# Two-layer encoder step: the feed-forward block reordered into an up phase and a down phase, both in seven-product form

## Chip, cores and metric

One core of one Trainium2 chip runs the whole program. The metric is the device time of one execution in microseconds (us); lower is better. The kernel before was run three times: 3388.15, 3389.70 and 3393.11 us.

## What is computed

The reference is one inference step of two layers over 1,152 tokens (a prompt of 1,024 and 8 samples of 16). Only the end of each layer is touched by the change:

```python
x = x + jnp.einsum('blc,cd->bld', o, lp['w_out'])
f, new_fconv = _convffn(_rmsnorm(x, lp['norm2_g']), past['fconv'],
                        lp['ffn_w_up'], lp['ffn_conv_w'], lp['ffn_w_down'])
x = x + f

def _convffn(h, buf, w_up, conv_w, w_down):
    a = jnp.einsum('bld,df->blf', h, w_up)          # 1024 -> 2 * 2816
    a, buf_new = _causal_dwconv(a, buf, conv_w)     # width 3, per channel
    gate, up = jnp.split(a, 2, axis=-1)
    return jnp.einsum('blf,fd->bld', jax.nn.silu(gate) * up, w_down), buf_new
```

All of it is in float32. On the chip each float32 product is made of three products of rounded parts: weight-high by activation-high, weight-high by activation-low, weight-low by activation-high.

## The kernel before

**Layout.** Channels lie on the 128 partitions, tokens along the free dimension (`TOK` = 1152). The residual `x` has 8 tiles of 128 channels (`KD`), and each half of the hidden width has 22 tiles (`FF_TILES`). A block of tokens is 384 wide (`NB` = 3 blocks), a half is 576 (`HALF`). `h_split` (`h2`) holds the high and low part of the gained input.

**Engines.** TensorE (PE) multiplies. ScalarE (ACT) rounds weights and activations to their high part (`w_high`, L257; `hi`, L280), copies sums out of PSUM (`keep_sums`, L2483) and does the silu (`gate`, L2478). GpSimd (POOL) subtracts to get the weights' low part (`w_low`, L266; `lo`, L302 and L2302), forms sums of weight blocks (`weight_sums`, L2292), adds kept sums to `x` (`add_sums`, L2412) and copies the convolution's states. VectorE (DVE) scales what leaves PSUM by the norm factor into `ffn_row` (`take`, L2580), convolves with three taps (`convolve`, L2601, in two halves per later tap), multiplies gate and up (`product`, L2623), and adds to `x` (`mix_adds`, L2663; `add`, L2687). SyncE (SP) issues all weight loads in order (`w_load`, L240), two raw slots deep. Every engine runs its own list in order and meets the others only at semaphores.

**Order.** `ffn_tiles` (L88) writes the order by hand and every engine walks it. For each group of four up tiles (gate and up of two hidden tiles), two "mix" tiles of the group before are put in between. An up tile is 3 token blocks x 8 channel tiles x 3 products, each 384 columns wide: 72 matmuls. A mix tile is a part of the down projection in Strassen's form: a 2x2 block product with 7 block products in place of 8, of sums of weight blocks (`A11` to `S4`) with sums of activation blocks (`B11` to `T4`), 14 steps of 6 matmuls, each 288 columns wide: 84 matmuls. The sums are made by `sums_early`, `lows_early`, `sums_late` and `lows_late` (L2631 to L2655). There are 44 up tiles, 18 mix tiles and 4 plain down tiles in a layer.

```python
for q in range(parts):
    mixes = [("mix", q - 1, h) for h in range(2)] if 1 <= q < parts - 1 else []
    for i in range(4):
        tiles.append(("up", 4 * q + i, (i % 2) * FF_TILES + 2 * q + i // 2))
        if mixes and i in (1, 2):
            tiles.append(mixes[i - 1])
tiles += [("down", t // 2, t) for t in range(2 * parts - 4, 2 * parts)]
```

**Around it.** `norm_out_stage` (L1985) projects with `w_out`, adds to `x` and prepares the norm; its SP list loads the first four up tiles. `x` stays in on-chip memory throughout the feed-forward stage (`ffn_stages`, L2181). `invert` (L2574) and three square roots on ACT make the norm factors at the start of the stage, and the last down tiles overlap the next norm.

## Time and profile before

| what | value |
|---|---|
| median of three executions | 3389.7 us (3388.15 to 3393.11) |
| span of the profiled execution, first to last instruction | 3371.8 us |
| median less that span | 17.9 us |
| feed-forward stage of layer 0, 869.0 to 1691.6 us | 822.6 us, PE busy 817.2 us |
| feed-forward stage of layer 1, 2523.5 to about 3345 us | the same length |

Which of the three executions was profiled is not told, so the span is compared with their median. The time is the whole execution; the span runs from its first to its last instruction. "Busy" of PE is the union of its matmuls. A matmul's own duration includes its way through the array, so neighbours overlap and the distance of their starts is what counts. In the rows, `L277 PE MATMUL` is line 277 on PE, `out<-in` are names of buffers, `xN` is a count, and a value in brackets is idle time ahead of the instruction with what ended it.

### The profile page before, as it was taken

To read this page: it belongs to the slowest core of one execution; us is meant where nothing else is said; L and a number is where in the kernel's file an instruction comes from. 1 tells how busy PE (TensorE), PEld (TensorE's weight loads), DVE (VectorE), ACT (ScalarE), POOL (GpSimd) and SP (SyncE) were. 2 spreads that over 40 slices of the span, in tenths; PEclk is the share of its full clock that TensorE was granted. 3 is DMA by queue.
4 is the path that set the end of the run, shared out by engine and by line. 5 is a ranking of instruction groups with operands and counts; after the bars stand their busy time and mean duration, and the time that the engine had idled before them with its cause. 6 is when DMAs were issued, how large, how long until landed. Compare 5 with 4: busy or idle time off the path is not lost. (4 is left out here: it accounts for less than half of the span.)

```text
span 3371.8 us, 58772 instructions
## 1 busy us (share of the span) xinstructions
PE 3176.0 (94%) x24374; PEld 2981.0 (88%) x24374; DVE 2225.2 (66%) x3577; ACT 1072.1 (32%) x1899; POOL 1343.1 (40%) x1142
## 2 busy tenths in 40 slices
PE   7999997889999999999989999979899999999997
PEld 5988975779999999999988898648799999999996
DVE  5496564563677776777766855546528767777777
ACT  3244244243222222222233432532432222222222
POOL 3222110214356666655342212002244666556643
PEclk9999998799999999999999999979999999999998
DMA  5733231201111111111155312320010111111111
GB/s 188 197 109 106 87 114 45 83 18 39 36 45 38 45 45 44 51 38 45 43 182 163 105 70 89 108 111 9 30 42 32 44 45 50 39 44 38 44 52 66
DMA packets 128624, 234.24 MB, mean 69 GB/s; under 512 B 34084, under 2 KB 84516, under 8 KB 125288
## 3 DMA queue, kind: packets, MB, share of 16 engines
q1 hardware_dynamic: 126280, 227.35, 20.8%
q8 instruction: 193, 3.16, 0.4%
q10 hardware_dynamic: 2080, 3.15, 0.3%
q14 instruction: 71, 0.58, 0.1%
HBM read 173.54 MB, written 54.43 MB: 68 GB/s over the span
## 5 line engine op out<-in xcount | busy, mean ns | idle before, releaser
L277 PE MATMUL PS<-h_split,w_split 128*128 128x384 f32 x3072 | 1057.6, 344 | 21.6 <-PEq L204 9.5
L279 PE MATMUL PS<-h_split,w_split 128*128 128x384 f32 x3072 | 1040.9, 339 | 0.0
L278 PE MATMUL PS<-h_split,w_split 128*128 128x384 f32 x3072 | 1037.8, 338 | 0.0
L277 PEld LDWEIGHTS PS<-h_split,w_split 128*128 128x128 f32 x3072 | 586.3, 191 | 41.2 <-issue 16.0
L272 POOL TENSOR_TENSOR w_split<-w_full,w_split 128x1024 fp32r<-128x1024 f32 (+1 forms) x156 | 384.0, 2463 | 529.4 <-ACT w_split L264 529.4
L278 PEld LDWEIGHTS PS<-h_split,w_split 128*128 128x128 f32 x3072 | 578.7, 188 | 2.4
L279 PEld LDWEIGHTS PS<-h_split,w_split 128*128 128x128 f32 x3072 | 578.7, 188 | 0.0
L264 ACT CAST w_split<-w_full 128x1024 fp32r<-128x1024 f32 (+1 forms) x158 | 165.9, 1052 | 696.9 <-PE PS L279 454.5
L2677 DVE TENSOR_TENSOR x<-x,PS 128x576 f32<-128x576 f32 x360 | 271.5, 754 | 150.0 <-PE PS L2365 137.0
L2363 PE MATMUL PS<-ffn_act_mixed,mix_high 128*128 128x288 f32 x1008 | 299.6, 297 | 6.3 <-POOL mix_low L2311 6.3
L2364 PE MATMUL PS<-ffn_act_mixed,mix_high 128*128 128x288 f32 x1008 | 300.8, 298 | 0.0
L2365 PE MATMUL PS<-ffn_act_mixed,mix_low 128*128 128x288 f32 x1008 | 299.5, 297 | 0.0
L2420 POOL TENSOR_TENSOR x<-x,kept_sum 128x576 f32<-128x576 f32 x144 | 204.0, 1428 | 49.2 <-ACT kept_sum L2491 35.2
L2614 DVE SCALAR_TENSOR_TENSOR ffn_up<-ffn_row,par,ffn_up 128x584 f32<-128x584 f32 x176 | 215.3, 1261 | 3.0
L2363 PEld LDWEIGHTS PS<-ffn_act_mixed,mix_high 128*128 128x128 f32 x1008 | 190.3, 189 | 12.0 <-POOL mix_low L2311 12.0
L2364 PEld LDWEIGHTS PS<-ffn_act_mixed,mix_high 128*128 128x128 f32 x1008 | 189.5, 188 | 0.0
L2365 PEld LDWEIGHTS PS<-ffn_act_mixed,mix_low 128*128 128x128 f32 x1008 | 189.4, 188 | 0.0
L2614 DVE SCALAR_TENSOR_TENSOR ffn_gate<-ffn_row,par,ffn_gate 128x584 f32<-128x584 f32 x176 | 178.6, 1055 | 3.1
L2595 DVE TENSOR_TENSOR ffn_row<-PS,square_sums 128x256 f32<-128x256 f32 x88 | 37.1, 422 | 191.2 <-PE PS L279 191.2
L277 PE MATMUL PS<-o_hi,w_split 128*128 128x384 f32 x384 | 131.8, 343 | 5.5 <-DVE o_lo L1045 3.5
L1473 ACT ACTIVATE diff_P<-PS,diff_stat 128x128 f32<-128x128 f32 (+7 forms) x128 | 95.7, 748 | 128.4 <-DVE diff_stat L1397 128.2
L279 PE MATMUL PS<-o_hi,w_split 128*128 128x384 f32 x384 | 129.5, 337 | 0.0
(441 smaller groups left out, 5895.9 us busy)
## 6 DMA issues: line engine op xcount, KB each, us to landing
w_full<-in_w_up SPq DMA_DIRECT2D x88, 512.0 KB, 3.2
w_full<-in_w_down SPq DMA_DIRECT2D x44, 512.0 KB, 3.3
w_full<-in_w_in SPq DMA_DIRECT2D x40, 512.0 KB, 3.4
kq_keep<-split_rows SPq DMA_DIRECT2D x128, 128.0 KB, 2.4
kq_row<-kq_keep SPq DMA_DIRECT2D x32, 512.0 KB, 4.1
x<-x_keep SPq DMA_DIRECT2D x2, 4608.0 KB, 17.2
w_full<-in_w_out SPq DMA_DIRECT2D x16, 512.0 KB, 3.4
gdn_y<-y_keep SPq DMA_DIRECT2D x2, 3456.0 KB, 11.2
```

Source lines behind the costliest of these rows:

```text
L264: act.copy(ws[:, slot_of(n), 0, 0:w], wf[:, n % WSLOTS, 0:w]).then_inc(w_hid, 1)
L272: pool.tensor_tensor(ws[:, slot_of(n), 1, 0:w], wf[:, n % WSLOTS, 0:w], ws[:, slot_of(n), 0, 0:w].bitcast(F32), ALU.subtract).then_inc(w_l ...
L277: pe.matmul(out, w_hi, a_hi, start=first, stop=False)
L278: pe.matmul(out, w_hi, a_lo, start=False, stop=False)
L279: return pe.matmul(out, w_lo, a_hi, start=False, stop=last)
L1473: act.activation(Pb[:, v % 2, c, 0:n], S(c)[:, 0:n], ACT.Exp, bias=stat[:, 0, v, c:c + 1], accum_out=stat[:, 1, v, c:c + 1]).then_inc(p_do ...
L2363: pe.matmul(out, w_hi, a7[:, 0, b, cols], start=fresh, stop=False, skip_group_check=True)
L2364: pe.matmul(out, w_hi, a7[:, 1, b, cols], start=False, stop=False, skip_group_check=True)
L2365: mm = pe.matmul(out, w_lo, a7[:, 0, b, cols], start=False, stop=True, skip_group_check=True)
L2420: pool.tensor_tensor(xs, xs, kept_sum[(M_SUMS * k + i) % 3][:, :], ALU.add).then_inc(sad, 1)
L2614: ins = dve.scalar_tensor_tensor(out=acc[:, a:b], in0=row[:, tap + a:tap + b], scalar=w(tap), in1=acc[:, a:b], op0=ALU.mult, op1=ALU.add)
L2677: dve.tensor_tensor(xs, xs, mixed_out(s), ALU.add).then_inc(added, 1)
```

## The change

The stage is split into an up phase and a down phase.

- **Up phase.** The first 2 hidden tiles are made plainly (4 up tiles of 72 matmuls). The other 20 are made in 20 pairs: gate tile and up tile together, 4+4 channel tiles, 576+576 tokens, as a 2x2 block product with 7 products (`MOVING`, each 2 x 4 x 3 = 24 matmuls of 288 columns), so 168 matmuls in a pair. The sums `T1` to `T4` of the input halves are formed once, at the start of the stage, in the place of `x` and of the hidden buffers.
- **x spilled.** `x` is written to device memory tile by tile in the stage before (`spill`), scaled in place by the norm's gain (`scale`), turned into the sums, and read back at the end of the up phase (`load_x`).
- **Activations in device memory.** Each hidden tile is stored (`store_act`) and loaded again in the down phase.
- **Down phase.** Three groups of 6 hidden tiles, 4 pairs in a group (12 pairs), each 7 products of 2 x 3 x 3 = 18 matmuls of 288 columns, so 126 in a pair. Ahead of each group ("border": pairs 19, 23 and 27, counted from 0) seven moving operands of 1,728 elements per partition are replaced: loaded, summed, rounded and subtracted. 4 hidden tiles remain for two plain passes as before.
- **Weights.** Blocks of 128x512 (up) or 128x384 (down), 4 raw blocks, 4 sums and 7 low parts in a pair, each in one buffer, so the block of product i is replaced once product i of the pair before is done.
- **Moved work.** The first tap and the state copies go to ACT. Sums kept out of PSUM are joined by DVE (`join`) and then scaled into the row or added to `x` (`add_kept`).

```diff
 def ffn_tiles():
-    parts = FF_TILES // 2
-    tiles = []
-    for q in range(parts):
...
-    tiles += [("down", t // 2, t) for t in range(2 * parts - 4, 2 * parts)]
-    return tiles, 4 * parts
+    tiles = [("up", c, (c % 2) * FF_TILES + c // 2) for c in range(4)]
+    tiles += [("down", t // 2, t) for t in range(FF_TILES - 4, FF_TILES)]
+    return tiles
...
-                    for n in range(OUT_W + 4, FFN_W + 4):
-                        w_load(sp, l, n)
+                    def spill(n):
+                        sp.wait_ge(added, NB * (n + 1))
+                        sp.dma_start(x_keep[:, n, :], x[:, n, :]).then_inc(x_spilled, 16)
+                    for n in range(KD):
+                        w_load(sp, l, OUT_W + 4 + n)
+                        if n >= 1:
+                            spill(n - 1)
+                    spill(KD - 1)
...
+            UPS = FF_TILES - PLAIN
+            PAIRS = UPS + HK * GROUPS
+            BORDERS = tuple(UPS - 1 + HK * g for g in range(GROUPS))
+            MOVING = (B11, T1, T2, B22, T3, B21, T4)
+            BANK_OF = ("x", "z", "x", "z", "x", "y", "x")
...
+                    for s in range(PAIRS):
+                        for i, t in enumerate(MOVING):
+                            pe.wait_ge(blo, 7 * s + i + 1)
...
+                            elif i in (2, 3, 4):
+                                pe.wait_ge(kcp, 3 * s + i - 1)
+                            elif i == 5 and s >= 1:
+                                pe.wait_ge(ev, 4 * (s - 1) + 3)
+                            elif i == 6:
+                                pe.wait_ge(ev, 4 * s + 2)
+                            for j in range(2):
+                                cols = slice(HALF // 2 * j, HALF // 2 * (j + 1))
+                                for k in range(inner(s)):
...
+                                    mm = pe.matmul(out[:, j], w_lo[i][:, w], moving(t, s, 0, k, cols), start=False,
+                                                   stop=k == inner(s) - 1, skip_group_check=True)
+                            mm.then_inc(pdn, 1)
...
+                    for s in range(1, PAIRS):
+                        low_of(s, A11)
+                        sum_of(s, S1)
...
+                        sum_of(s, S2)
+                        low_of(s, S1)
...
+                        if border:
+                            first_low(g)
+                        sum_of(s, S4)
...
+                    for s in range(UPS + 1, PAIRS):
...
+                        if g is not None:
+                            t1_sum(g)
...
+                        upper_right(s)
+                        if g is not None:
+                            t2_sum(g)
+                        lower_right(s)
+                        if g is not None:
+                            low_of_sum(T1, g)
+                        upper_left(s)
+                        if g is not None:
+                            t4_sum(g)
+                            low_of_sum(T2, g)
+                        lower_left(s)
+                        if g is not None:
+                            t3_sum(g)
...
```

After a border, DVE begins the next pair with `low_of_rows` (B22's low part), `low_of_sum(T3)` and `low_of_sum(T4)`. POOL makes the low parts of B11 (`first_low`) and B21. ACT's list for a pair holds `keep_sum` three times, seven `high_of`, and in the up phase `first_tap`, `keep_state` and `gate`; at a border also `cast_sum` and `cast_rows`, with the cast of T4 ahead of the last `high_of` and of the next pair's `keep_sum`. `store_act(1)` stands on SP's list ahead of the loads of pair 1's first weight block.

## Rows read from the trace of the kernel before

**Rows 1.** The page: the span, and busy time, share and instructions of each engine.
```profile
span 3371.8 us, 58772 instructions
PE 3176.0 (94%) x24374; PEld 2981.0 (88%) x24374; DVE 2225.2 (66%) x3577; ACT 1072.1 (32%) x1899; POOL 1343.1 (40%) x1142
```

**Rows 2.** Busy time in windows: stretch, its length, then PE, PEld, DVE, ACT, POOL.
```profile
869.00:1691.60 822.60, 817.22 (x4978) 809.92 (x4978) 621.64 (x770) 223.02 (x288) 470.55 (x396) 1.00 0.13 43
996.00:1069.00 73.00, 72.65 (x454) 72.33 (x453) 55.33 (x68) 20.45 (x26) 45.91 (x38) 1.00 0.14 44
```

**Rows 3.** Whom PE waited for, 868 to 1691 us: total, times, longest.
```profile
PE PS L2363 <- POOL mix_low L2311: 3.2, 9, 0.4
PE PS L277 <- DVE h_split L2570: 0.9, 2, 0.5
```

**Rows 4.** PE in order of time: 36 matmuls apart (up tile), 72 apart (mix tile).
```profile
1015.22 0.34 PE L277 MATMUL PS<-h_split,w_split 128*128 128x384 f32 x1
...
1021.54 0.34 PE L277 MATMUL PS<-h_split,w_split 128*128 128x384 f32 x1
...
1023.88 0.30 PE L2363 MATMUL PS<-ffn_act_mixed,mix_high 128*128 128x288 f32 x1
...
1033.48 0.30 PE L2363 MATMUL PS<-ffn_act_mixed,mix_high 128*128 128x288 f32 x1
```

**Rows 5.** Single operations by line: duration in ns, min/median/max, over the whole span.
```profile
L2420 POOL TENSOR_TENSOR x<-x,kept_sum x144: 1418/1427/1440, 950.7 to 3223.5; 128x576 f32<-128x576 f32 x144
L2310 POOL TENSOR_TENSOR mix_low<-w_full,mix_high x36: 1342/1585/1827, 944.6 to 3212.2; 128x512 fp32r<-128x512 f32 x36
L2311 POOL TENSOR_TENSOR mix_low<-mix_sums,mix_high x36: 2382/2388/2399, 946.4 to 3213.6; 128x1024 fp32r<-128x1024 f32 x36
L2491 ACT COPY kept_sum<-PS x144: 628/642/644, 949.9 to 3222.0; 128x576 f32<-128x576 f32 x144
L2289 ACT CAST mix_high<-w_full x36: 614/616/617, 942.2 to 3209.5; 128x512 fp32r<-128x512 f32 x36
L2481 ACT ACTIVATE ffn_gate<-ffn_gate x44: 1180/1182/1186, 896.2 to 3288.1; 128x1168 f32<-128x1168 f32 x44
L2470 ACT CAST ffn_act_mixed<-ffn_act_sums x18: 1641/1642/1647, 933.9 to 3178.0; 128x1728 fp32r<-128x1728 f32 x18
L2677 DVE TENSOR_TENSOR x<-x,PS x360: 753/754/756, 950.7 to 3228.5; 128x576 f32<-128x576 f32 x180
L2651 DVE TENSOR_TENSOR ffn_act_mixed<-ffn_up,ffn_act_mixed x18: 1357/1358/1359, 935.5 to 3179.7; 128x1152 fp32r<-128x1152 f32 x18
L2614 DVE SCALAR_TENSOR_TENSOR ffn_gate<-ffn_row,par,ffn_gate x176: 812/827/3007, 890.8 to 3287.2; 128x584 f32<-128x584 f32 x176
```

**Rows 6.** DVE in order of time, 1626 to 1634 us: four taps in a row.
```profile
1626.03 7.48 DVE L2614 SCALAR_TENSOR_TENSOR ffn_gate<-ffn_row,par,ffn_gate 128x584 f32<-128x584 f32 x4
```

**Rows 7.** POOL in order of time in the same stretch.
```profile
1626.01 5.28 POOL L272 TENSOR_TENSOR w_split<-w_full,w_split 128x1024 fp32r<-128x1024 f32 x2
```

**Rows 8.** DVE in order of time where POOL ran nothing of its own beside it.
```profile
1136.03 3.17 DVE L2614 SCALAR_TENSOR_TENSOR ffn_gate<-ffn_row,par,ffn_gate 128x584 f32<-128x584 f32 x4
```

**Rows 9.** DMA issues: size of one, median us from issue to landing.
```profile
x<-x_keep SPq DMA_DIRECT2D x2, 4608.0 KB, 17.2
```

**Rows 10.** Start of the stage: DVE's last inversion, its first take.
```profile
885.91 2.57 DVE L2578 RECIPROCAL PS<-PS 128x384 f32<-128x384 f32 x1
888.38 1.00 DVE L2591 TENSOR_TENSOR ffn_row<-PS,square_sums 128x384 f32<-128x384 f32 x2
```

**Rows 11.** Windows after idle stretches of PE; the column ahead of the last two is its clock.
```profile
21.00:26.70 5.70, 0.13 (x2) 0.05 (x1) 4.89 (x6) 2.41 (x4) 0.00 (x0) 0.89 0.29 58
1702.00:1708.00 6.00, 5.62 (x18) 5.62 (x19) 5.41 (x5) 0.49 (x1) 5.22 (x4) 0.50 1.00 307
1708.00:1710.00 2.00, 2.00 (x12) 2.00 (x12) 2.00 (x5) 1.54 (x3) 0.57 (x1) 0.95 0.99 420
```

**Rows 12.** PE in order of time: the first matmul after a shorter wait.
```profile
45.90 0.64 PE L277 MATMUL PS<-h_split,w_split 128*128 128x384 f32 x1 [3.71 <-DVE h_split L631]
```

1188 lines of the change are left out of this document (790 added, 398 removed).

## The prediction

> **What bounds the kernel now.** Read the page first: PE is busy for 3176 of 3371.8 us and no other engine for more than two thirds [rows 1]. Then the windows: the feed-forward stage of layer 0 takes 822.6 us and PE is idle for 5.4 of them; one group of four up and two mix tiles takes 73.0 us, again and again [rows 2]. The list of PE's waits says what is in that idle time: 3.2 us, nine times, for the low part of the mix weights, and 0.9 us at the start [rows 3]. So this stage is bound by the number of matmuls and by what one costs. The order of time gives that: 36 matmuls of 384 columns in 6.32 us, 175.6 ns each, and 72 of 288 columns in 9.60 us, 133.3 ns each [rows 4]. Check: 288 x 0.1756 + 168 x 0.1333 = 73.0 us. The two lines differ by 42.3 ns for 96 columns, so a matmul costs 0.44 ns a column and about 6 ns beside it. Everything that the change takes from PE is time; everything that it puts on the others costs only where PE has to wait.
>
> **Products.** Gate and up of one hidden tile cost 144 x 0.1756 = 25.28 us. A pair costs 168 x 0.1333 = 22.40. The gain is 2.88 us, 20 pairs in each of two layers: 115.2 us. The down phase has 12 pairs of 126 matmuls where there were 18 mix tiles of 84, 1512 either way, and the four plain tiles stay: nothing. The nine waits for mix weights go with the mix tiles: 6.4 us in two layers [rows 3]. What is late next is told below. The Trainium skill, page "TensorE: Matmul & The Clock Gate", section "Back-to-back issue gap", speaks against this change: with a weight load ahead of each matmul it puts the spacing at about 81 ns for 128 columns and 131 ns for 512, so columns would be cheap and matmuls dear. On a straight line between these, an estimate, a pair would cost 17.1 us for 16.5 before, and the term would be a loss of 26 us. The rows of this kernel disagree, and the sum goes by the rows.
>
> **A pair of the up phase beside its products (22.4 us).** ACT: seven casts of 512 at 0.62, three copies at 0.64, a silu at 1.18 and two first taps of the same width [rows 5] and small copies, 11 us. POOL: eleven operations of 512 columns, 1.34 alone [rows 5], 14.7 us at most. DVE: four taps twice, 3.17 a set [rows 8], three joins and a scaling from PSUM at 0.75 [rows 5], five scalings from memory and the product, 13 us in all. But DVE and POOL exclude each other: four taps that take 3.17 us alone [rows 8] took 7.48 [rows 6] beside two POOL subtractions of 1024 columns [rows 7], 2.16 us more for each. DVE's instructions with two inputs in on-chip memory wait for the POOL instruction in progress, and the other way round. POOL holds the path for 2.1 ns a column, 1.08 us for 512, 11.9 us in a pair; DVE's part of this kind is 7.9 us by its columns (8 x 584, 3 x 576, 1152 at about 1.04 ns). Together 19.8 of 22.4: it fits. Following the order, the tightest place is ACT's first copy of a pair, which stands behind the up tile's first tap and is done about 1.3 us ahead of need. I take 0 for the steady pairs; the bound is 0.5 us a pair, 20 us in all. The down pairs (16.8 us, blocks of 384) have more room: POOL 11 x 1.0, DVE 5. Stores and loads of activations are on SP's queue and cost 0 by themselves: x, 4608 KB, came back in 17.2 us [rows 9], within pair 20. Without that cover the silu of tile 21 would hold ACT, and PE behind it; that is inside the first border's bound.
>
> **Start of the stage, per layer.** The last inversion ends at 888.5 us, where DVE takes the first tile [rows 10]. Now the square roots stand between eight scalings of x on ACT (1.16 each), and POOL forms T1, T3 and T2 of 2,304 elements, about 4.8 us each by 2.1 ns. DVE's taps of the first tiles wait for these. Then the product of tile 1 comes at about 9 us behind the old order, `store_act(1)` holds SP until then, and the first block of pair 1 comes 3 us later; ACT waits for it with the copy that PE's fourth product needs. Without contention PE loses 3.4 us, with every collision 10. I take 8, nearer the upper end, as rows 6 and 7 show the collisions to be the rule.
>
> **First border (pair 19 into 20).** T1 to T4, B22 and two more operands, 1,728 elements each. A DVE pass costs 1.9 us (1.36 for 1152 [rows 5], the rest 0.6), a POOL pass 3.6, an ACT cast 1.64 to 1.8 [rows 5]. The last one, T4, can be loaded only once the pair is done, and then takes a load, four DVE instructions, a cast and a pass, with 14.4 us of products to hide them. Without collisions PE loses 8 us in all, with them 18. I take 14.
>
> **The other two borders.** DVE needs nine passes, 17 us, in the pair and the start of the next, beside joins and adds. From the landing of B11, 7.0 us into the border pair, to the fourth product of the next pair (due 24.0) there are seven passes. Without collisions PE loses 4.5 us. With them, each of DVE's two instructions in a pass lets one of POOL's by, among them passes of 3.6 us for B11 and B21: 15.2 us of POOL in the same stretch. T2's low part comes at 31.5 us for 25, and the sum of three waits is 13.6. I take 11, two times.
>
> **End.** The late weights land about 2 us ahead of need; 1 to 2 us, I take 1.5. The spilling itself: eight stores beside the output products, each issued once its tile is added, behind loads that wait for later events anyway: 0. If the norm's start were late for it, ACT's scaling would be; it is in the start's bound.
>
> **Sum.** Gains 115.2 + 6.4 = 121.6 us, 60.8 a layer. Losses a layer 8 + 14 + 22 + 1.5 = 45.5, 91 in all. Net -30.6: the profiled span of 3371.8 becomes 3341.2, and the median, which stands 17.9 above that span, 3359.1 us. Lower bounds of the losses, 3.4 + 8 + 9 + 1 = 21.4 a layer, give 3310.9. Upper, 10 + 18 + 27.2 + 2 = 57.2, give 3382.5.
>
> **Rivals.** (1) **The clock goes too**, slower. In the borders PE then waits over 6 us at a time. This trace shows its clock at 0.89 as the mean of 5.7 nearly idle us, so it fell in them, and half speed (1.2 for 2.4 GHz) for 6 us after a longer gap, 3 us of work lost [rows 11]; a wait of 3.71 us was already followed by a matmul of 0.64 for 0.34 us [rows 12]. With the upper bounds and two or three such falls at 2.5 us in a layer, 7.5 more: 2 x 3.9 above the old time, 3397.5. It decides from a loss of 60.8 us a layer. For it: every collision in rows 6 and 7; against: the second border needs the order of each race to go wrong. The steady pair's bound, 20 us, would end on the same side. (2) **The collisions stay out of the way**: POOL runs about a pair ahead and its blocks fill while DVE waits; then the lower bounds hold, 3311 to 3325. For it: the group's POOL is busy for only 45.9 of 73 us [rows 2]. Against: at a border both lists have a backlog. (3) **The change doesn't save what it says**, as the matmul costs by its number: 40 pairs lose 0.6 each instead of gaining 2.88, above 3480. Rows 4 speak against it on both widths.
>
> **The numbers.** Forecast (losses between, 3325 to 3385) 0.47, rival 2 0.30, rival 1 with the steady pair's bound 0.22, rival 3 0.01. Of the forecast's cases 0.07 lie within 0.2% (6.8 us, about what a measurement of this kernel tells from no change). Of rival 1's, 0.02 do as well. So faster 0.70, same 0.09, slower 0.21. The range 3310 to 3400 reaches to rival 2's bound and over rival 1's price.
>
> **What would show it.** In a window of ten steady up pairs 224 us, with PE busy throughout; if it is 230 or more, the pair is not bound by products. In PE's waits: at the start for a sum kept by ACT, at borders for low parts by DVE (T2, B22, T4), about 14, 11 and 11 us. DVE's passes of 1152 well over 1.36 us in the mean would show collisions; a clock under 1.00 in the window behind a border, rival 1. The forecast is wrong if the borders together take under 20 or over 50 us a layer.

## The result, and the profile after

The changed kernel is slower: 3410.9 us (median of 4, 3406.4 to 3421.5) against 3388.9 us, ratio 1.0081 with a 95% interval of 1.0056 to 1.0107. Run again (e10 below) it gave 3413.0 against 3379.5, ratio 1.0105 (1.0076 to 1.0135). The forecast was 3359.1 us and its range ended at 3400, so both the sign and the range were missed.

The profiled execution took 3421.5 us, the slowest of its four, and its span is 3419.7, so only 1.8 us lie around a span. The 17.9 us that the prediction set between span and median was no such margin. With 1.8 us around it, the execution profiled before took some 3373.6 us, less than any that was timed (3376.9 is the lowest on record), so it was an unusually fast one. The two spans differ by 47.9 us, the medians by 22 to 34. Of the 47.9 us, 5.8 were there before layer 0's feed-forward stage began (874.87 against 869.04 us).

The page after, to be held against [rows 1]:

```profile
span 3419.7 us, 62290 instructions
PE 3108.8 (91%) x25334; PEld 2903.6 (85%) x25334; DVE 2382.9 (70%) x3303; ACT 1318.4 (39%) x2457; POOL 1658.1 (48%) x1224
```

The products did go: PE is busy for 67 us less, although there are 960 matmuls more. But the span grew, and POOL is busy for 315 us more, ACT for 246, DVE for 158. (Busy time holds what an engine stands behind another one inside an instruction.) The windows of layer 0 show where the time went (stretch, its length, then PE, PEld, DVE, ACT, POOL; the clock and DMA stand last). They are the whole stage, for [rows 2], then ten steady up pairs, and the three borders, each as the border pair and the one after it (the first one as pairs 20 and 21):

```profile
874.87:1717.10 842.23, 780.17 (x5458) 768.07 (x5458) 699.84 (x633) 346.28 (x568) 626.40 (x437) 0.97 0.24 82
1149.83:1377.81 227.98, 224.94 (x1682) 222.94 (x1681) 212.52 (x190) 97.50 (x171) 178.16 (x131) 1.00 0.21 72
1400.61:1459.00 58.39, 41.27 (x255) 39.81 (x254) 55.86 (x44) 23.08 (x38) 45.05 (x29) 0.85 0.49 170
1475.65:1527.23 51.58, 39.54 (x255) 38.20 (x254) 44.17 (x31) 21.52 (x32) 42.22 (x26) 0.87 0.16 48
1560.55:1611.61 51.06, 39.35 (x254) 38.42 (x253) 43.04 (x31) 21.43 (x32) 40.15 (x25) 0.87 0.16 49
```

Two down pairs without a wait take 33.33 us (pair 25, for one, is 16.66). So a border costs 25, 18 and 18 us. PE's busy time splits these: at the first border PE is idle for 17.1 us (58.39 less 41.27) and its products take 7.9 us more than at full speed (41.27 less 33.33); at the later ones it is idle for 12.0 and 11.7 us, and the products take 6.2 and 6.0 more, with the clock at 0.85 to 0.87 in the mean. In these windows DVE is busy for 84 to 96% of the time. The list of PE's waits in the same stage, for [rows 3], says what it stood for (total, times, longest):

```profile
PE PS L2514 <- DVE t_highs L2999: 14.6, 3, 5.6
PE PS L2514 <- DVE kept_sum_c L3057: 11.9, 4, 5.1
PE PS L2514 <- ACT kept_sum_a L2735: 11.0, 19, 5.4
PE PS L2514 <- issue: 8.4, 4, 5.4
PE PS L2514 <- POOL block_low L2590: 5.0, 3, 3.8
PE PS L265 <- DVE ffn_row_up L2953: 2.8, 1, 2.8
```

`t_highs L2999` is the low part of a T, `kept_sum_c L3057` the join that the seventh product waits for, `kept_sum_a L2735` the copy by ACT that the third product waits for. The 5.4 us under "issue" stand ahead of the second product of pair 20, which needs T1's low part, and they end 0.1 us behind DVE's last instruction for it, so they are a wait for a low part too (PE and DVE in order of time):

```profile
1408.57 0.58 PE L2514 MATMUL PS<-t_highs,block_high 128*128 128x288 f32 x1 [5.41 <-issue]
```
```profile
1407.72 0.75 DVE L2999 TENSOR_TENSOR t_highs<-t_raw,t_highs 128x576 fp32r<-128x576 f32 x1
```

The kept sum at the start and the low parts of T2 and T4 at the borders are waits that the prediction named. At the start it had named the fourth product; the long wait, 5.4 us, is ahead of the third and 2.5 us more ahead of the fourth. The join and T1's low part it had not named.

The stage adds up like this. All lengths are distances between starts of PE in layer 0; "full speed" is 175.6 ns for a matmul of 384 columns, and for 288 columns what the undisturbed pairs show, 22.26 us for 168 and 16.67 us for 126.

| per layer, us | at full speed | before | after |
|---|---|---|---|
| before, the whole stage | 808.5 | 822.6 | |
| after, four plain tiles | 50.6 | | 58.5 |
| pair 0 | 22.3 | | 34.2 |
| pairs 1 to 19 | 423.0 | | 433.0 |
| first border (20, 21) | 33.3 | | 58.4 |
| later borders (23, 24 and 27, 28) | 66.7 | | 102.6 |
| the other six down pairs | 100.0 | | 100.0 |
| late tiles and their wait | 50.6 | | 55.5 |
| sum | 808.5, 746.5 | 822.6 | 842.2 |

The change gains 62.0 us at full speed and loses 95.7 to waits and a slow clock where the kernel before lost 14.1: 81.6 more. That is 19.6 us a layer and 39 in two. Layer 1 took 841.0 us.

### The profile page after: what moved, and what is told of

It reads as the page before. It is cut to its first block and busy times, and to the rows that moved or that the text cites. A ratio compares the mean times of both kernels' runs of the same rounds, so it can differ in the third digit from the quotient of the medians.

```text
span 3419.7 us, 62290 instructions
## 1 busy us (share of the span) xinstructions
PE 3108.8 (91%) x25334; PEld 2903.6 (85%) x25334; DVE 2382.9 (70%) x3303; ACT 1318.4 (39%) x2457; POOL 1658.1 (48%) x1224
## 3 DMA queue, kind: packets, MB, share of 16 engines
q1 hardware_dynamic: 192616, 303.46, 27.1%
## 5 line engine op out<-in xcount | busy, mean ns | idle before, releaser
L2514 PE MATMUL PS<-t_highs,block_high 128*128 128x288 f32 x1856 | 566.3, 305 | 101.2 <-DVE t_highs L2999 29.0
L2518 PE MATMUL PS<-t_highs,block_low 128*128 128x288 f32 x1856 | 560.0, 302 | 0.0
L2516 PE MATMUL PS<-h_split,block_high 128*128 128x288 f32 x1680 | 502.0, 299 | 0.0
L2514 PEld LDWEIGHTS PS<-t_highs,block_high 128*128 128x128 f32 x1856 | 361.0, 195 | 115.3 <-issue 62.3
L265 PE MATMUL PS<-h_split,w_split 128*128 128x384 f32 x1152 | 413.6, 359 | 25.4 <-PEq L198 10.2
L2590 POOL TENSOR_TENSOR block_low<-block_sum,block_high 128x512 fp32r<-128x512 f32 (+1 forms) x256 | 416.1, 1634 | 21.1 <-ACT block_high L2698 21.1
L2514 PE MATMUL PS<-h_split,block_high 128*128 128x288 f32 x1392 | 413.6, 297 | 10.1 <-issue 5.9
L2518 PE MATMUL PS<-h_split,block_low 128*128 128x288 f32 x1392 | 412.2, 296 | 0.0
L267 PE MATMUL PS<-h_split,w_split 128*128 128x384 f32 x1152 | 393.9, 342 | 0.0
L266 PE MATMUL PS<-h_split,w_split 128*128 128x384 f32 x1152 | 393.1, 341 | 0.0
L2516 PE MATMUL PS<-x_lows,block_high 128*128 128x288 f32 x1280 | 379.0, 296 | 0.0
L2518 PEld LDWEIGHTS PS<-t_highs,block_low 128*128 128x128 f32 x1856 | 361.2, 195 | 0.0
L2516 PEld LDWEIGHTS PS<-h_split,block_high 128*128 128x128 f32 x1680 | 323.2, 192 | 0.0
L2514 PEld LDWEIGHTS PS<-h_split,block_high 128*128 128x128 f32 x1392 | 264.1, 190 | 12.8 <-issue 8.4
L265 PEld LDWEIGHTS PS<-h_split,w_split 128*128 128x128 f32 x1152 | 221.3, 192 | 44.5 <-issue 16.7
```

What stands on the lines that cost most here:

```text
L265: pe.matmul(out, w_hi, a_hi, start=first, stop=False)
L266: pe.matmul(out, w_hi, a_lo, start=False, stop=False)
L267: return pe.matmul(out, w_lo, a_hi, start=False, stop=last)
L2514: pe.matmul(out[:, j], w_hi[i][:, w], moving(t, s, 0, k, cols), start=FRESH[i] and k == 0, stop=False, skip_group_check=True)
L2516: pe.matmul(out[:, j], w_hi[i][:, w], moving(t, s, 1, k, cols), start=False, stop=False, skip_group_check=True)
L2518: mm = pe.matmul(out[:, j], w_lo[i][:, w], moving(t, s, 0, k, cols), start=False, stop=k == inner(s) - 1, skip_group_check=True)
```

## The experiments

Pairs are counted from 0. "Stage" is from the first plain matmul to the first late one; it was 767.9 us before (869.04 to 1636.94). "Start" is the four plain tiles with pairs 0 and 1, "a later border" the border pair with the next one. Two values are layers 0 and 1. Each ratio is to the kernel before on the same chip.

| kernel | ratio (95%), or one time | stage | start | steady pair | first border | later ones, mean |
|---|---|---|---|---|---|---|
| after | 1.0081 (1.0056 to 1.0107) | 786.7, 785.7 | 115.3, 114.2 | 22.80, 22.81 | 58.4, 58.2 | 51.4 |
| e10, after again | 1.0105 (1.0076 to 1.0135) | 785.9, 776.4 | 115.3, 116.6 | 22.80, 22.27 | 58.4, 57.0 | 50.9 |
| e3 | 3371.5 for 3383.9 | 758.4, 758.5 | 115.3, 114.3 | 22.80, 22.80 | 44.6, 45.8 | 44.0 |
| e6 | 3404.2 for 3381.6 | 774.0, 773.2 | 115.4, 114.2 | 22.80, 22.80 | 58.9, 58.2 | 45.0 |
| e5 | 3407.6 for 3379.5 | 774.3, 784.3 | 116.1, 115.3 | 22.27, 22.80 | 57.2, 58.9 | 50.0 |
| e9 | 3423.6 for 3381.6 | 784.2, 781.9 | 115.3, 115.3 | 22.81, 22.81 | 58.9, 58.4 | 49.2 |
| e4 | 1.0099 (1.0084 to 1.0115) | 787.5, 778.1 | 115.3, 116.6 | 22.80, 22.27 | 58.9, 57.1 | 51.6 |
| e7 | 1.0082 (1.0066 to 1.0099) | 786.3, 787.4 | 115.3, 115.3 | 22.81, 22.81 | 58.5, 59.0 | 51.2 |
| e2 | 1.0062 (1.0047 to 1.0077) | 778.2, 778.1 | 117.0, 116.9 | 22.27, 22.27 | 57.0, 57.1 | 51.7 |
| e8 | 1.0045 (1.0030 to 1.0060) | 775.1, 772.2 | 116.7, 115.8 | 22.27, 22.27 | 55.7, 55.4 | 50.5 |
| e11 | 1.0056 (1.0037 to 1.0075) | 775.5, 772.0 | 116.0, 116.0 | 22.27, 22.27 | 56.7, 55.1 | 50.4 |
| e12 | 1.0061 (1.0041 to 1.0081) | 772.4, 773.0 | 115.7, 115.9 | 22.27, 22.27 | 54.4, 54.6 | 50.8 |
| e15 | 3414.0 for 3381.4 | 778.8, 779.5 | 118.1, 117.5 | 22.27, 22.27 | 57.1, 58.0 | 51.5 |
| e1 | 1.0097 (1.0080 to 1.0114) | 786.4, 784.5 | 116.5, 115.1 | 22.62, 22.64 | 59.5, 58.5 | 51.7 |
| e17 | 1.0139 (1.0123 to 1.0155) | 788.8, 789.6 | 117.0, 118.7 | 22.80, 22.79 | 58.2, 58.4 | 51.4 |
| e13 | 1.0081 (1.0067 to 1.0096) | 779.7, 779.6 | 113.0, 111.9 | 22.80, 22.80 | 54.2, 54.4 | 50.7 |
| e14 | 1.0065 (1.0047 to 1.0082) | 772.7, 781.1 | 116.6, 114.3 | 22.27, 22.80 | 53.0, 55.3 | 50.6 |
| e16 | 1.0037 (1.0025 to 1.0050) | 773.0, 774.9 | 117.2, 116.5 | 22.27, 22.27 | 53.9, 53.4 | 51.2 |
| e18 | 1.0061 (1.0046 to 1.0076) | 774.8, 773.1 | 117.1, 117.1 | 22.27, 22.27 | 54.0, 53.8 | 50.8 |

(In e3, e13, e14, e16 and e18 the first border is given with what pair 19 lost to it, 1.3 us in e3's layer 0, 2.9 to 4.1 us in the others; e1's steady pair is a mean, its pairs 1 to 3 stood at 22.27.)

**The control: after again (e10).**

> The changed kernel as it is, as the control for what runs beside it. If its first median (3410.9 us, 1.0081 of before) was the kernel's own: 1.007 to 1.010 again, steady up pairs at 22.80 us or at 22.27 us, pairs 20 and 21 together at 57 to 59 us, 24 and 25, 28 and 29 (the border pair and the one after it) at 51 to 52 us each.

The borders came out again within 1.3 us, the later ones at or just under the lower end of what was expected, and the ratio just over it. But the steady pairs did not come out again: 22.80 us in layer 0 and 22.27 in layer 1, of the same code in the same execution. This is taken up below with e17.

**Whose work fills the borders (e3).** GpSimd's block sums and lows, and ACT's roundings of those sums, were cut to 32 of 384 columns in the down phase. So most of that rounding work is left out.

```diff
-                        w = slice(0, wide(s))
+                        w = slice(0, wide(s) if s < UPS else 32)
```

> In the down phase POOL's sums and low parts of weight blocks, and ACT's casts of the sums, are done on 32 columns of 384 only; all waits stay. Left out: most of the weights' rounding work in the 12 down pairs, so the output of the down projection is another. Theory A, collisions between DVE and POOL make the borders long: pairs 23 and 24 together lose about 6 to 9 us where they lost 18, pairs 20 and 21 about 12 to 15 where they lost 25, and the time falls by 50 to 65 us. Theory B, DVE's list by itself (nine passes, and their order) makes them long: each border loses within 3 us of what it lost, and the time falls by under 15.

The first border fell by 12 to 14 us and the later ones by 7, the stage to 9.5 us under that of before, and the time of the one execution to 12 us under the kernel before. The fall of the time, some 40 us from the changed kernel, lies between the theories and nearer to A. The same 31 instructions of DVE at the second border are busy for 34.7 us in e3 and for 44.2 in the changed kernel, so most of what went is DVE's standing. But e3 also shortens GpSimd's and ACT's own lists, and collisions remain in it: GpSimd's lows of B11 and B21 are as before, and the add that meets the first of them still takes 3.53 us. So the 10 to 12.5 us that a border still costs are not the price without collisions; no run here is free of them. A whole GpSimd instruction held DVE out in the changed kernel, as this pair of rows shows (DVE and POOL in order of time at the third border):

```profile
1572.37 3.93 DVE L3071 TENSOR_TENSOR x<-x,kept_sum_b 128x576 f32<-128x576 f32 x1
```
```profile
1571.75 3.93 POOL L2633 TENSOR_TENSOR h_split<-h_raw,h_split 128x1728 fp32r<-128x1728 f32 x1 [0.70 <-DVE t_raw L3013]
```

The add takes 0.8 us alone. It stands behind the low of B11, and the seventh product of the border pair stands behind it in turn. The Trainium skill, page "SBUF — State Buffer", section "Terms", says of the port pair that VectorE and GpSimd share that it is "exclusive, held for the full instruction"; the rows agree.

**Which of GpSimd's work it is (e6).** At the later borders the lows of B11 and B21 are ACT's copies of the highs; GpSimd's two differences are left out.

```diff
-                        if border:
-                            first_low(g)
+                        if border and g == 0:
+                            first_low(g)
...
+                            act.copy(b_rows(h2, 1, B11), b_rows(h2, 0, B11).bitcast(F32)).then_inc(rdy[B11], 1)
```

> At the two later borders the lows of B11 and B21 are the scalar engine's copies of the highs, not GpSimd's differences; the differences are left out. It takes 9.6 us of GpSimd's instructions out of each later border, the block lows stay. Theory A, those two passes are what the vector engine collides with: its add of 3.9 us falls to 0.8 us and the border pair with the next goes from 51 to 52 to 44 to 46 us, as in e3, where the blocks' work was cut too. Theory B, it is GpSimd's block work as well: 48 us or more.

Theory A: each later border went from 51.4 to 45.0 us. The window of one (pairs 23 and 24):

```profile
1483.68:1528.46 44.78, 37.77 (x254) 36.85 (x253) 36.05 (x31) 24.64 (x34) 29.82 (x22) 0.89 0.18 55
```

Held against the same border above, POOL is busy for 12.4 us less and DVE for 8.1 us less, with the same 31 instructions. The 8.1 us are what DVE stood behind the two differences. That GpSimd's own list is shorter as well, and gives its block lows earlier, is not separated here from the collisions.

**DVE's own list (e5, e9, e4).** e5 takes T1's sum of two staged blocks, so it waits for no load and computes another sum:

```diff
-                        dve.wait_ge(cin[B11], 16 * (g + 1))
-                        difference(T1, g, st12, B11_RAW)
+                        dve.wait_ge(st22_in, 16 * g)
+                        difference(T1, g, st12, st22)
```

> At the two later borders T1's sum is taken from two staged blocks, so that it waits for no load; it computes another sum than T1's. In the changed kernel the vector engine stands 7.1 us before it, until B11's block lands, and is then busy without a gap for 43 us. Theory A, the border is the length of the vector engine's list from that landing on: T1's sum starts 3 us earlier (at the end of T1's product), and the border pair with the next falls from 51.5 by 3 us to 48 to 49 us, the time by 10 to 14 us. Theory B, other waits set it (scalar engine's roundings, GpSimd): the pairs stay within 1 us of 51.5 us, the time within 4 us.

It came out between the two, nearer to B: 50.0 us. At the third border DVE starts 3.0 us earlier (5.1 us into the pair for 8.0), but it then waits 1.9 us for a product ahead of its first join, which it had not done before. In e9 DVE's five lows at these borders are copies of the highs:

```diff
-                            ins = dve.tensor_tensor(out, raw, high.bitcast(F32), ALU.subtract)
+                            ins = dve.tensor_copy(out, high.bitcast(F32))
```

> At the two later borders the vector engine's lows of T1 to T4 and B22 are copies of the highs, not differences (left out); the instructions, their order and waits stay, and a copy should take about half as long. Theory A, the vector engine's own list is the length of the border: 7 us less work there, and the border pair with the next falls from 51 to 52 us by 5 to 8 us. Theory B, the chain through the scalar engine and GpSimd sets it: it falls by less than 3 us.

49.2 us in the mean (47.6 to 50.0), so 2 us less for lows of half the length: theory B. One of the reasons is in DVE's rows. The first low takes what was expected, and the next stands behind GpSimd:

```profile
1504.90 0.75 DVE L3003 CAST h_split<-t_highs 128x1152 fp32r<-128x1152 f32 x1
...
1511.52 3.03 DVE L3003 CAST h_split<-t_highs 128x1152 fp32r<-128x1152 f32 x1
```

Its one time, 3423.6 us, is above the changed kernel's although its stages are 3 us shorter; 8 us of it lie ahead of layer 0's stage, in untouched code. So single times are read here only by their stages. In e4 the order at these borders was changed: both joins ahead of T2's sum, the adds behind T1's low.

```diff
-                        upper_right(s)
-                        if g is not None:
+                        if g is None:
+                            upper_right(s)
+                            lower_right(s)
+                        else:
+                            upper_right(s, 0)
+                            lower_right(s, 0)
                             t2_sum(g)
-                        lower_right(s)
-                        if g is not None:
                             low_of_sum(T1, g)
+                            upper_right(s, 1)
+                            lower_right(s, 1)
```

> In the two later border pairs DVE joins the lower right sum, which PE's seventh product waits for, ahead of T2's sum and of the two adds. Theory A, the seventh product waits 5 us because DVE stands in POOL's 3.9 us pass with an add that nobody needs yet: the wait is gone in pairs 23 and 27, and with it a slow start of the clock, but T2's low part comes later by up to 2 us; the time falls by 8 to 20 us. Theory B, the shared interface is full and any order only moves the wait: the seventh product's wait goes and the second and third products of the next pair lose it again; the time changes by under 5 us.

Theory B: the seventh product's wait went and the next pair's grew by the same (PE then waits 8.6 to 10.1 us there for ACT's first sum), 51.6 us as before. The order of DVE's list moves a wait, it does not shorten the border.

**The clock (e7).** After each of the long waits of the borders (3.8 us and more) the clock stands at half, 0.50 to 0.56 in the windows behind them in layer 0, and the first matmul takes 0.58 us for 0.30 (in one case 0.37):

```profile
1510.02 0.58 PE L2514 MATMUL PS<-t_highs,block_high 128*128 128x288 f32 x1 [4.22 <-DVE t_highs L2999]
```
```profile
1510.00:1515.00 5.00, 4.66 (x18) 4.33 (x18) 5.00 (x4) 1.49 (x2) 3.10 (x3) 0.50 0.13 39
```

A product there takes 3.8 to 5.4 us for 2.4. e7 puts work into the waits:

```diff
                         for i, t in enumerate(MOVING):
+                            if (s, i) in FILLED:
+                                pe.wait_ge(ev, 4 * (s - 1) + (4 if i == 6 else 3))
+                                for _ in range(14):
+                                    pe.matmul(PS[:, 2 * ((s + 1) % 2) if i == 6 else 5, 384:512], ones[:, :], ones[:, :],
+                                              start=True, stop=True)
                             pe.wait_ge(blo, 7 * s + i + 1)
```

> 14 products of TensorE into columns that nothing reads stand ahead of each of the seven long waits of the borders (the border pairs' seventh product, the second of the pair after each, and the fifth and seventh of pair 20), about 3 us of work in waits of 3.8 to 5.6 us. Theory A, the half clock after those waits costs what the step lengths show (about 2 us each at 3.79 to 5.43 for 2.38): the granted clock stays at 1.0 there, 7 waits give back some 14 us per layer, the time falls by 20 to 28 us to 3383 to 3391 us. Theory B, the vector engine's list sets the end of the borders: the clock stays up, but TensorE only comes earlier to the next wait; each later border falls by 2 us at most, the time by 4 to 12 us.

Theory B. In three of the seven places of a layer the work lay in the wait and the clock stayed up: the fifth product of pair 20 took 2.5 us for 4.5, the seventh of the two later border pairs 2.5 for 3.8 to 4.5. What it gave was lost at once. In pair 20 the step with the next wait took 10.14 us for 8.13. At the second border the low of T2 let PE go at 1509.07 us, where it was 1509.03 in the control e10, whose stage had begun 0.6 us later: DVE's list had not come forward. In three places the work overran or stood one product too early, in the last it had run out, and the clock was at 0.50 behind the waits for T2 all the same. So what a full clock behind T2's waits would give, where a product takes 5.4 us, is not shown.

**The start (e2, e8, e11, e12, e15).** In e2 the second store stands behind pair 1's first loads, and ACT keeps the first sum ahead of four roundings:

```diff
                     load_22(1)
-                    store_act(1)
                     load_first_column(1)
                     load_lower_left(1)
+                    store_act(1)
```

> At the start of the stage alone: SP stores tile 1's activations behind the two weight loads of pair 1, not ahead of them, and ACT takes pair 0's first kept sum ahead of four casts. Theory A, the two orders hold PE: pair 0 (34.2 us where its products take 22.3) falls by 7 to 10 us, and the time by 14 to 20. Theory B, POOL's long subtractions and DVE's taps, which exclude each other, are late anyway: pair 0 falls by under 3 us, and the wait is put down to a low part of POOL or DVE.

Pair 0 became 36.1 us, not shorter: its longest wait, 6.1 us, now stands ahead of the fifth product, for the last sum that ACT keeps. The time fell all the same, because both layers' steady pairs stood at 22.27. e8 adds one GpSimd instruction per row instead of one per three or four rows:

```diff
-                        pool.tensor_tensor(out, a, b, ALU.subtract).then_inc(csum[t], 1)
+                        for k in range(out.shape[1]):
+                            ins = pool.tensor_tensor(out[:, k], a[:, k], b[:, k], ALU.subtract)
```

> GpSimd's operations over three and four rows of 576 columns (10.9, 7.4, 3.9 us) are cut into one per row, on top of the start of e2 (the second store behind the first loads, the first sum kept ahead of four roundings). Theory A, what costs is that the vector engine waits for the end of a whole GpSimd instruction: its adds of 3.9 us at the borders fall to under 2.5 us, the tap passes of 11.1 us at the start shrink, and the borders lose 3 to 4 us less each (48 us for 51.5), the time 10 to 20 us under that of e2 (3407 us). Theory B, what costs is the sum of the work of both engines on what they share: each piece is stood for in its turn, the borders stay at 51 to 52 us, the time within 5 us of e2.

Both theories hold in part. At the start, the first four taps took 11.14 us in the changed kernel:

```profile
899.05 11.14 DVE L2970 SCALAR_TENSOR_TENSOR ffn_gate<-ffn_row_gate,par,ffn_gate 128x584 f32<-128x584 f32 x4 [1.34 <-ACT ffn_gate L2718]
```

and 7.04 in e8, with GpSimd's work beside them longer for it (10.85 us for two passes before, 13.30 in eight pieces):

```profile
899.12 7.04 DVE L2975 SCALAR_TENSOR_TENSOR ffn_gate<-ffn_row_gate,par,ffn_gate 128x584 f32<-128x584 f32 x4 [1.34 <-ACT ffn_gate L2721]
```

The gain did not last: DVE's next taps took longer in e8, and in both kernels it is done with the first hidden tile's product at 919.6 to 919.9 us. The borders gained 1.2 to 1.7 us. The stages are 3 to 6 us shorter than e2's and the ratio is 1.0045 for 1.0062, with intervals that overlap. In e8 PE's longest wait at the start is 7.02 us for a sum kept by ACT. ACT itself was standing in its queue for a GpSimd sum of the next pair:

```profile
956.25 0.62 ACT L2701 CAST block_high<-block_sum 128x512 fp32r<-128x512 f32 x1 [9.28 <-POOL block_sum L2584]
956.78 0.63 ACT L2738 COPY kept_sum_b<-PS 128x576 f32<-128x576 f32 x1
```

e11 puts ACT's three kept sums of pair 0 right behind their products:

```diff
                     keep_sum(0, 0)
-                    for i in (S4, S3, A12, A22):
-                        high_of(0, i)
+                    high_of(0, S4)
+                    keep_sum(0, 1)
+                    high_of(0, S3)
+                    high_of(0, A12)
+                    keep_sum(0, 2)
+                    high_of(0, A22)
```

> On top of e8: at the start the scalar engine keeps the second and third sum of pair 0 right behind their products, where it had four roundings, and then one of pair 1, ahead of them; in e8 TensorE waits 7.0 us for the third sum while the scalar engine waits 9.3 us for a GpSimd sum of pair 1. Theory A, pair 0 is long because the scalar engine's list puts pair 1's work first: pair 0 falls from 36.8 by 7 to 10 us to 27 to 30 us, GpSimd's lows of the last two blocks being next, and the time by 12 to 20 us under e8's (3395.6 us). Theory B, GpSimd's own list sets pair 0: it falls by 3 us at most, the time by 6 us or less.

Pair 0 fell to 27.1 us, as theory A has it, and pair 1 rose from 22.3 to 31.3: a wait as long, 7.06 us, one pair on. The time did not fall.

```profile
981.06 0.58 PE L2514 MATMUL PS<-t_highs,block_high 128*128 128x288 f32 x1 [7.06 <-ACT kept_sum_a L2738]
```

e12 takes the last plain blocks ahead of T1's low, makes T3's low ahead of the taps, and rounds T4 earlier at the first border:

```diff
-                    low_of_sum(T1)
                     take(3)
+                    low_of_sum(T1)
+                    low_of_sum(T3)
                     finish(1)
-                    low_of_sum(T3)
                     low_of_sum(T4)
```

> On top of e11: the vector engine takes the last plain blocks ahead of T1's low (TensorE waits 3.4 us for them in e8) and makes T3's low ahead of tile 1's taps; at the first border the scalar engine rounds T4 ahead of a block sum. Theory A: the four plain tiles fall from 57.6 by 2.5 us, the first border (pairs 20 and 21, 55.6) by 1.5 us, in each layer, the time by 5 to 9 us under e11's. Theory B, the same work only stands later in the same lists: within 3 us of e11, pair 0 longer by what the plain tiles lose.

The plain tiles did fall by 2.5 us and the first border by 0.5 to 2.3, and pairs 0 and 1 took most of the 2.5 back: the start is 115.7 us where e11 had 116.0. By the time it is theory B. All orders of the same work so far give 114.2 to 117.0 us. e15 tried to take the work itself away; ACT copies the highs of T1 to T4 in place of their lows, and the differences are left out:

```diff
+                                for u in (T1, T3, T2, T4):
+                                    act.copy(x_rows(xr, u), thi[:, u].bitcast(F32)).then_inc(rdy[u], 1)
```

> At the start the lows of T1 to T4 are the scalar engine's copies of the highs, made after T4's rounding; the differences of the vector engine (3 passes of 2304 columns, 2.4 to 3.6 us each) and of GpSimd (one, 7.4 us) are left out. Plain tiles, pair 0 and pair 1 together take 115.3 us in the changed kernel, 98.4 if TensorE never waited. Theory A, the work of these passes and what they collide with is the length of the start: 105 to 109 us. Theory B, it is the order of the scalar engine's list (kept sums behind roundings of blocks): within 3 us of 115.3 us.

118.1 and 117.5 us, within the 3 us of theory B and far from A. But the copies were put behind T4's rounding, and PE waited 5.71 us for a sum that ACT kept behind them. The edit made a new wait of its own, so it says nothing on the price of the work. That price stays open.

**The steady pairs (e1, e13, e17).** e1 keeps the first sum ahead of the next first tap in ACT's list:

```diff
+                        if s >= 1:
+                            keep_sum(s, 0)
                         if 1 <= s <= UPS:
                             first_tap(s + 1, 1)
                             keep_state(s + 1, 1)
-                        keep_sum(s, 0)
+                        if s == 0:
+                            keep_sum(s, 0)
```

> ACT takes the first kept sum of a pair out of PSUM ahead of the up tile's first tap, not behind it. Theory A, the order of ACT's list costs the steady pair its 0.5 us: a pair of the up phase falls from 22.80 to about 22.3 us, and the time by 19 x 0.5 x 2 = 19 to 22 us. Theory B, the interface that DVE and POOL share bounds the steady pair: the wait moves to another product and the pair stays within 0.15 us of 22.80. The losses at the start and at the borders stay as they are by both.

The wait of the third product went and one of 0.3 us came ahead of the seventh, for the join: 22.7 us for most pairs, theory B. What the two lengths differ in showed in e10, where one execution has both. DVE from the same point of pair 4 on, first layer 0 (22.80 us a pair), then layer 1 (22.27):

```profile
1036.41 2.67 DVE L2970 SCALAR_TENSOR_TENSOR ffn_gate<-ffn_row_gate,par,ffn_gate 128x584 f32<-128x584 f32 x2 [1.34 <-ACT ffn_gate L2718]
...
1046.43 2.35 DVE L2986 TENSOR_TENSOR ffn_up<-ffn_gate,ffn_up 128x1024 f32<-128x1024 f32 x1
...
1050.00 0.74 DVE L3057 TENSOR_TENSOR kept_sum_b<-kept_sum_b,PS 128x576 f32<-128x576 f32 x1
...
2714.76 1.56 DVE L2970 SCALAR_TENSOR_TENSOR ffn_gate<-ffn_row_gate,par,ffn_gate 128x584 f32<-128x584 f32 x2 [1.34 <-ACT ffn_gate L2718]
...
2723.91 1.23 DVE L2986 TENSOR_TENSOR ffn_up<-ffn_gate,ffn_up 128x1024 f32<-128x1024 f32 x1
...
2727.61 0.76 DVE L3057 TENSOR_TENSOR kept_sum_b<-kept_sum_b,PS 128x576 f32<-128x576 f32 x1 [1.18 <-PE PS L2518]
```

In layer 1 DVE waits 1.18 us for PE ahead of the join: PE sets the pace. In layer 0 it arrives without a wait; its taps and its product take 1.1 us more each for the same work, because it meets other instructions of GpSimd. The loop of DVE, ACT and PE then stays at 22.80 us a pair; that nothing in it can catch up is a reading of these rows, and no run tests it. The windows of one pair in either layer say the same, PE idle 0.3 us in the one and not at all in the other:

```profile
1149.22:1172.02 22.80, 22.49 (x170) 22.29 (x169) 21.25 (x19) 9.76 (x18) 17.81 (x14) 1.00 0.20 73
2826.02:2848.29 22.27, 22.27 (x171) 22.27 (x170) 19.41 (x19) 10.05 (x19) 18.17 (x13) 1.00 0.21 75
```

In the profiles with the change's own start, pair 0 was 34.2 us long where the pairs were 22.80, and 35.2 to 35.8 where they were 22.27. e17 therefore delays PE once in pair 0:

```diff
+                            if (s, i) == (0, 5):
+                                pe.wait_ge(upf, 2 * PLAIN * NB)
+                                for _ in range(8):
+                                    pe.matmul(PS[:, 2, 384:512], ones[:, :], ones[:, :], start=True, stop=True)
```

> The changed kernel with 8 products of TensorE into columns that nothing reads, about 1.7 us, ahead of pair 0's sixth product: it delays TensorE once in each layer and does nothing else. Theory A, the distance between TensorE and the lists of the other engines, set once at the start, fixes the length of all steady pairs: pair 0 becomes 35.5 to 36 us, the pairs after it 22.27 in both layers, which gives back 19 times 0.53 for 1.7, some 8 us in each layer that stood at 22.80; the time is 1.003 to 1.006 of before. Theory B, pair 0's length is a companion of something else (where a DMA landed, the engines' order in that run): the pairs stay at 22.80 in most layers, and the time is 3 us longer.

Theory A fell. Pair 0 took 36.0 and 37.5 us and the pairs stayed at 22.80 in both layers, at 1.0139 of before. The length of pair 0 is a companion, then, and not the cause; presumably the others' lists move along with a PE that comes later. What tips the loop to one side at the start stays open. e13 is e12 with the borders' lows of B11 and B21 on DVE, tile 2's first tap earlier in ACT's list, and pair 1's first sum kept ahead of the next tap. Shown is the tap:

```diff
+                        if s == 0:
+                            first_tap(2, 0)
+                            keep_state(2, 0)
                         if behind:
                             high_of(n, S4)
```

> e12, with two more edits: at all three borders the vector engine makes the lows of B11 and B21 (two passes of 1728 columns, some 1.9 us each) that GpSimd made in 3.9 to 7.5 us; and the scalar engine makes tile 2's first tap ahead of pair 1's fourth rounding and keeps pair 1's first sum ahead of the next tap (in e12 the vector engine stands 6.1 us before that tap, TensorE then 4.8 us before that sum). Theory A, the place and the order of the work cost: the first border (pairs 20 and 21) falls from 54.5 to 48 to 51 us, the later ones from 50.8 to 46 to 48 us, pair 1 from 28.5 to 23 to 25 us, some 16 us per layer, and the time from 1.0061 of before to 0.997 to 1.000. Theory B, the work itself costs wherever it stands: less than 5 us per layer, the time 1.003 to 1.006 of before.

The start is the shortest of all (113.0 and 111.9 us, so here an order did gain 3 to 4) and the first border fell to 54. But the pairs stood at 22.80 in both layers, 20 us in all, and the stage is 7 us longer than in e12.

**The work kept, but moved (e14, e16, e18).** e14 is the changed kernel with the lows of B11 and B21 on DVE, at all borders:

```diff
+                    def first_low(g):
+                        dve.wait_ge(chi[B11], g + 1)
+                        if g == 0:
+                            dve.wait_ge(csum[T1], 2)
+                        dve.tensor_tensor(b_rows(h2, 1, B11), b_rows(h2f, 1, B11), b_rows(h2, 0, B11).bitcast(F32),
+                                          ALU.subtract).then_inc(rdy[B11], 1)
```

> The changed kernel with the first of these edits alone: the lows of B11 and B21 on the vector engine at all three borders. Theory A, GpSimd's long passes shut the vector engine out and hold up its own block lows: each later border falls from 50.6 to 51.6 by 3 to 4 us, the first from 58.4 by 5 us, the time by 20 to 25 us to 1.002 to 1.004 of before. Theory B, the vector engine's list is full, and 3.8 us more in it are 3.8 us more of border: 52 to 55 us, the time the same or more.

Between the theories: 3 to 5 us less at the first border, 0.8 at the later ones, whose two windows are

```profile
1464.93:1516.88 51.95, 39.98 (x254) 38.60 (x253) 41.64 (x34) 21.43 (x32) 35.10 (x23) 0.88 0.17 52
3223.35:3273.14 49.79, 37.86 (x255) 36.43 (x254) 41.76 (x34) 21.43 (x32) 35.81 (x23) 0.93 0.16 50
```

At a later border the same two passes gave 6.4 us where they were left out (e6) and 0.8 where DVE made them, three instructions more in its list (34 for 31). e16 is e12 with this edit:

> e13 without its two edits of pair 1: e12, with the lows of B11 and B21 on the vector engine at the borders. Theory A, only the steady pairs held e13 back: they stand at 22.27 in both layers as in e12, the three borders are as in e13 (some 5 us per layer less than e12's), and the time is 1.002 to 1.004 of before. Theory B, the borders give nothing once the start is right: 1.005 or more.

The ratio, 1.0037, is what theory A gave and the lowest of those that keep the arithmetic. Its stages are not shorter than e12's, though (773.0 and 774.9 for 772.4 and 773.0): the first border gained 1 us, the start lost as much. So what sets the two ratios apart, whose intervals overlap, lies outside the stage and is no merit of the edit; by the stages it is theory B. e18 moves T4's rounding at the later borders behind the next pair's first two kept sums:

```diff
                             cast_rows(B21, border)
-                            cast_sum(T4, border)
...
+                        if after is not None and after >= 1:
+                            cast_sum(T4, after)
```

> On top of e16: at the two later borders the scalar engine rounds T4 behind the next pair's first two kept sums, where it stood ahead of the first. Theory A, the order of its list costs what TensorE waits for that sum (3.5 us, twice a layer): each later border falls from 50 to 52 us to 47 to 49 us, the time from 1.0037 of before to 1.000 to 1.002. Theory B, the vector engine's list sets the border: the wait reappears at the lows of T2, B22 or the seventh product, the border stays within 1.5 us and the time within 3 us of e16's.

Theory B for the border: the wait of 3.5 us for ACT's sum went, and the same product then waited 5.1 us, up to 1494.55 us in layer 0, where DVE's low part of T2 had ended at 1494.44; 50.8 us. (The trace puts that wait down to "issue".) The time was some 8 us above e16's, outside the 3 us of theory B, with stages as long as e16's. No version that keeps the arithmetic came under the kernel before: the best stages, 772 to 775 us, are 4 to 7 us above 767.9. Only e3, with most of the down phase's rounding of weights left out, was faster, in its one execution and by its stages.

## Why the prediction was wrong

**What held.** The bound, and the price of a product: the full-speed length of the stage fell by 62.0 us a layer for the 57.6 forecast (matmuls of 288 columns came at 132.5 ns, and the up tiles before at 175.6). Rival 3, the matmul that costs by its number, is out. The Trainium skill, page "TensorE: Matmul & The Clock Gate", section "Back-to-back issue gap", gives about 81 ns for 128 columns and 131 ns for 512; on a straight line between them, an estimate, 288 columns would come at 102 ns. The traces do not agree for these widths. Of the waits, the ACT sum at the start and DVE's lows of T2 and T4 at the borders came much as named. The spill of x cost at most 0.5 us: the output products beside it take 108.75 us in layer 0 of both kernels, and the stage follows 2.2 us behind them for 1.65. The load of x was issued by 1415.5 us and landed within 10.6, well ahead of the first add at 1436.97. The undisturbed down pairs took 16.66 us.

**What failed is the size of the losses.** Each term was put too low:

| term, per layer | prediction (bounds) | measured |
|---|---|---|
| start | 8 (3.4 to 10) | 16.5 (plain 4.6 more than before, pair 0 11.9) |
| steady up pairs | 0 (to 10) | 10.0, or 0 where they stand at 22.27 |
| first border | 14 (8 to 18) | 25.1 |
| each later border | 11 (4.5 to 13.6) | 18.0 |
| end (wait for the late weights) | 1.5 (1 to 2) | 1.9 |
| sum | 45.5 (21.4 to 57.2, without the pairs' 10) | 89.5 |

Gains of 60.8 a layer less 89.5 would be 28.7 lost, and 19.6 were. The rest is on the side of the gains: 4.4 us more at full speed, 3.5 us of small waits before that went as well, and 1.1 that the whole end lost less than its wait.

The decisive step is the price of a border: "with them 18", and "the sum of three waits is 13.6" at the later ones, as upper bounds with every collision. They counted PE's waits at full clock. PE's idle time alone, 17.1, 12.0 and 11.7 us, lies inside the bounds of 18 and 13.6; the 7.9, 6.2 and 6.0 us by which its products were slowed come on top, 20 us a layer that the sum had at nothing and rival 1 at 7.5. Without them the borders would read 41 us a layer and not 61. This splits the loss, it does not name its cause: in the three places where e7 took the slow products away, PE idled for as long instead.

What sets the length is shown in part. e3 and e6 show that GpSimd's work, by collisions and by its own length, makes 12 to 14 us of the first border and 6 to 7 of a later one. The bounds without collisions, 8 and 4.5, no run tests: 10 to 12.5 us remained in e3 and e6, each with collisions left in it. At the second border DVE's list begins 7.7 us into the pair and is then full for 43 us; from T1's sum to T4's low part it took 39.2 us in the changed kernel and 30.0 in e3. e4, e7 and e18 each took one wait of a border away and the next grew; e5 and e9, which started DVE's list earlier or shortened it, gained 1.4 and 2.2 us. No single wait explains a later border, and leaving out GpSimd's work is the one thing that moved it by 6 us or more. At the first border a new order (e12) and the move of two passes (e14) gained 3 to 5.

At the start the step that failed is "with every collision 10": 16.5 us were lost, 12.4 of them more idle time of PE and 4.1 slower products. Here the waits alone were over the bound. Which work sets it stays open, as e15 does not answer it.

By its own signs the prediction did better: the borders together took 61 us a layer, over the 50 at which it calls itself wrong, DVE's passes of 1152 had a mean of 2.27 us for 1.36 in the largest group, and the clock fell to 0.50. Its sign for the steady pairs did not work: ten of them took 228.0 us, between its 224 and its 230, and 10 us a layer were lost.

**Rival 1** had the sign and the place right: "the clock goes too", in each border, to half speed. It decides from 60.8 us a layer, and 89.5 were lost. But e7 shows that the clock alone is not what decides: held up in three places of a layer it gave nothing, as PE then waited for the same instruction of DVE. For the waits for T2 that is not shown. It was given 0.22; its second condition, that the steady pair's bound would end on the same side, came true as well.

**The steady pair.** Zero was taken, with 0.5 us a pair as the bound, since ACT's first copy was reckoned 1.3 us ahead of need. 19.8 of 22.4 us on the path that DVE and GpSimd share "fits" as a sum, but a sum over one path does not show that four engines which meet in turn have slack everywhere, and this loop settles at 22.27 or at 22.80 us. Why it takes the one or the other stays open.

**The span.** 17.9 us were set between a span and a median, where 1.8 lie around a span. But the forecast is the old median less 30.6 us whatever stands between the two, so this did not cause the miss.

## What to carry to other kernels

Work that is hidden while it is spread evenly is not hidden where it comes in a block: price a border by the full list of the engine that must finish it, from the first instruction that can start to the last that is waited for, and take both engines that shut each other out into that sum. Price the slow products behind a long wait as well as the wait: here they were a third of a border. If undoing one wait makes the next as long, stop reordering and look for work to leave out; here only that moved the later borders by more than 2.2 us. And check whether a repeated step can settle at more than one length: compare the same step in two layers of one trace before explaining a difference between two kernels.

## What the runs showed of the hardware that was not expected

- One program gave steady pairs of 22.80 or 22.27 us in its two layers, and kept to one of them from the third pair of a layer to its last. Of the 18 layers profiled with the change's own up phase (after, e3 to e7, e9, e10, e14), 4 had 22.27. It is worth 10 us a layer, about as much as the 95% intervals above are wide (8 to 20 us).
- Cutting GpSimd's passes of 2304 columns into rows of 576 shortened the four DVE taps beside them from 11.14 to 7.04 us and lengthened two of its own passes from 10.85 to 13.30. By the end of the hidden tile nothing of it was left.
- Ahead of the stage, in a list of PE that the change leaves alone, the output projection took 108.7 to 109.0 us or 113.4 to 114.2. The longer one stood in 11 of the 38 layers profiled of the changed kernel and its variants. In e6's layer 0, one of them, the clock was at 0.50 in the projection's first part (column ahead of the last two):

```profile
775.00:785.00 10.00, 10.00 (x28) 6.97 (x28) 5.71 (x10) 4.30 (x6) 1.53 (x2) 0.50 0.00 0
```

- Products into unused columns, put into a wait of 4 to 5 us, kept the clock at full speed: the next product took 2.5 us and not 4.5. It gave nothing here, as another engine set the time.
